# A hybrid attention layer on eight cores: one embedding-gate block moved from the last stage in among the key/value blocks

## The chip, the cores and the metric

One Trainium2 chip, all eight of its cores, one launch. Each core computes 128 of the 1024 query rows of one layer and needs no data of another core; every core reads nearly all the weights itself. The metric is the device time of the slowest core in microseconds, taken as the median of several executions. A core has TensorE (PE, matrix products), VectorE (DVE), ScalarE (ACT), GpSimd (POOL) and SyncE (SP), each with its own in-order instruction queue; SP issues the weight transfers here.

## The reference

The layer projects x (1024 x 2048) with one matrix, attends in two ways, gates both, projects out, adds a gated embedding and normalises:

```python
proj = x @ w_in + b_in
qa, ka, va, ga, qb, kb, vb, gb, qi, ki, wi = jnp.split(proj, SPLIT_IDX, axis=-1)
ya = chunk_relpos_attention(qa, ka, va, rel_bias)      # 8 heads, a band of 9 chunks of 64 keys
qb, kb, qi, ki = rope(qb), rope(kb), rope(qi), rope(ki)
yb = indexed_sparse_attention(qb, kb, vb, qi, ki, wi, topk)   # 8 heads, one key/value head, top 256 keys
y = jnp.concatenate([ya * jax.nn.silu(ga), yb * jax.nn.silu(gb)], axis=-1) @ w_out
ple = jax.nn.sigmoid(x @ w_pg + b_pg) * (p_i @ w_ple)
return layer_norm(ALPHA * x + y + ple, ln_g, ln_b)
```

The top 256 keys of a query are found by 32 rounds of "eight largest, then strike them out".

## The kernel before, in words

**Number format.** Every float32 matrix product is done as three: each operand is split into a rounded part (`_hi`) and the rest (`_lo`), and TensorE adds hi times hi, hi times lo and lo times hi. A weight **slab** is 128 partitions by 1024 columns (512 KB). SP loads it into one of five `raw` buffers; ScalarE rounds it into `slab_hi` (L792); VectorE (L928) or GpSimd (L578) subtracts to give `slab_lo`. Four split slots exist, and seven from block GB0 on, where the dead space of `x_hi`/`x_lo` serves as three more (so these splits are then named `x_hi` and `x_lo`). The splits run three slabs ahead of the product, later up to six ahead.

**Blocks.** The weights are worked off in the order of the list `BLOCKS`. A block fills one or two of four ring banks of PSUM.

- K0 to K7 and V0 to V7 (keys and values of the eight band heads): two slabs each, in eight steps, 12 matmuls per step (tiles of 384 and 256 columns). A slab lasts four steps, so these blocks ask little of the transfers and much of TensorE. GpSimd takes all their splits.
- QI, QA, QB (queries), GA, GB (gates), PG0 to PG3 (embedding gate): eight slabs, eight steps of six 512-column matmuls each. A slab lasts one step. GpSimd takes every third split, and from GB0 on every sixth.
- PLE0 to PLE3: the product p_i @ w_ple, one slab, one step. OA0 to OA3 and OB0 to OB3: the output projection, four slabs each; OB needs the results of the sparse heads.

"Light steps" below are those of all blocks but K and V.

**Stages between steps.** `make_schedule()` gives every other piece of work a step number, and each engine walks the same list in the same order: `evac` (VectorE adds the bias, L1005), `sigmoid` (ScalarE, with a table load), `gate` (VectorE; for PG it multiplies with the bank of PLE and adds ALPHA x), `block_turn` (TensorE transposes a block), and for each head h `scores`, `least` (VectorE, the row maximum, L1033), `exp`, `norm` (L1040), two `turn`s (transposes of the probabilities, split by ScalarE L798 and VectorE L934), `pv`, `pv_sum` (VectorE, L1044, L1045, and the gate product L1049), and for a sparse head `y_hi` (ScalarE) and `y_lo` (VectorE, L1184), which hand its result to OB. The 64 top-k passes (L1098, L1103) lie under K2 to K7. The eight sparse heads (8 to 15) begin eight steps after V7; `B_PERIOD` is their spacing in steps and `B_STAGES` the offset of each stage within a head. All heads share the one buffer `pv_sum`.

**The last stage** is everything behind V7: 83 light steps with the eight sparse heads laid over them. GpSimd rotates each QB block after its evacuation (L494 to L499), loads the bias rows, and issues the loads of `ln_g` and `ln_b` at step OA0.

Of the kernel before, what the change touches and what calls it, by code (L numbers as in the profile page):

```python
# [30 lines left out]
H_A = 8  # L31
# [41 lines left out]


BLOCKS = (["K0", "V0", "QI0", "QA0", "GA0", "K1", "V1", "K2", "V2", "GA1", "K3", "V3", "QA1",
           "K4", "V4", "PG0", "PLE0", "K5", "V5", "QB0", "K6", "V6", "K7", "V7", "GB0", "QB1", "GB1",
           "PG1", "PLE1", "PG2", "PLE2", "PG3", "PLE3"]
          + [f"OA{j}" for j in range(4)] + [f"OB{j}" for j in range(4)])
BIASED = [b for b in BLOCKS if b[:2] in ("QI", "QA", "QB", "GA", "GB", "PG")]

# [40 lines left out]

B_PERIOD = 55, 8
B_STAGES = {"scores": 0, "least": 1, "exp": 2, "norm": 3, "pv": 10, "pv_sum": 11, "y_hi": 13, "y_lo": 14}
B_TURNS = 6, 8

# [4 lines left out]
def make_schedule():  # L132
# [48 lines left out]
    for i in range(H_B):  # L181
        at = e + 8 + B_PERIOD[0] * i // B_PERIOD[1]

# [27 lines left out]
def turn_no(*stage):  # L211
    return TURNS.index(stage)
# [70 lines left out]
def build_program(nc, shapes):  # L283
# [86 lines left out]
    b_hi, b_lo, yb_hi, yb_lo = sem("b_hi"), sem("b_lo"), sem("yb_hi"), sem("yb_lo")  # L370
# [139 lines left out]
    with es, nc.Block() as block:  # L510
# [401 lines left out]
        def _(dve):  # L912
# [128 lines left out]

            def pv(h):
                dve.wait_ge(pv_ok, h + 1)
                ch.link(nc.vector.tensor_copy(pv_sum[:], pv_ps[:, P:2 * P]))  # L1044
                ch.link(nc.vector.tensor_tensor(pv_sum[:], pv_ps[:, 0:P], pv_sum[:], ALU.add))  # L1045
                dve.wait_ge(turn_read, turn_no("block_turn", g_block(h)) + 1)
                at = bass.ts(h % H_A, P)
                y = pv_sum[:] if h >= H_A else y_f[:, at]
                nc.vector.tensor_tensor(y, pv_sum[:], gate_t[:, at], ALU.mult).then_inc(y_ok, 1)  # L1049

            done = 0
            for step in SCHEDULE:
# [27 lines left out]
                elif what == "dots":  # L1080

                    h = step[1]
# [55 lines left out]
                elif what == "k_evac":  # L1138
                    h = step[1]
# [7 lines left out]
                elif what == "v_evac":  # L1147
                    h = step[1]
# [10 lines left out]
                elif what == "v_turn":  # L1159
                    _, h, r = step  # L1160
# [5 lines left out]
                elif what == "turn":  # L1166
                    _, h, r = step
# [8 lines left out]
                elif what == "norm":  # L1176
                    norm(step[1])
                elif what == "pv_sum":
                    pv(step[1])
                elif what == "y_lo":  # L1180
                    h = step[1]
                    dve.wait_ge(yb_hi, h - H_A + 1)
                    y_hi, y_lo = y_parts(h)
                    nc.vector.tensor_tensor(y_lo, pv_sum[:], f(y_hi), ALU.subtract).then_inc(yb_lo, 1)  # L1184
                elif what == "layer_norm":
                    ch.wait()
                    ch.link(nc.vector.bn_aggr(mean_var[:], stats[:]))
                    nc.vector.tensor_scalar(dev[:, 0:1], mean_var[:, 1:2], LN_EPS, None, ALU.add).then_inc(root_in, 1)
                    dve.wait_ge(ln_in, 32)

                    def centred(j):
                        at = bass.ts(j, COL)
                        ch.step(nc.vector.scalar_tensor_tensor(row[:, at], row[:, at], mean_var[:, 0:1], ln_g[:, at], ALU.subtract, ALU.mult))


                    centred(0)
                    dve.wait_ge(root_ok, 1)
                    ch.link(nc.vector.reciprocal(dev[:, 2:3], dev[:, 1:2]))
                    nc.vector.scalar_tensor_tensor(dev[:, 3:4], mean_var[:, 0:1], -1.0, dev[:, 2:3], ALU.mult, ALU.mult).then_inc(root_in, 1)
                    for j in range(LN_VECTOR):  # L1200
                        if j:
                            centred(j)
                        ch.wait()
                        at = bass.ts(j, COL)
                        nc.vector.scalar_tensor_tensor(row[:, at], row[:, at], dev[:, 2:3], ln_b[:, at], ALU.mult, ALU.add).then_inc(row_out, 1)
# [67 lines left out]
```

## Time and profile before

| | |
|---|---|
| median of 3 runs | 625.41 us (624.35 to 661.26) |
| profiled execution, its own time | 621.37 us |
| its span, core 3, the slowest | 619.6 us |
| cores of that execution | 611.1 to 619.6 us |
| TensorE busy in the span | 94% |
| VectorE, ScalarE, GpSimd busy | 71%, 47%, 31% |
| GB/s over the span | 180 |

The profiled execution is 4.0 us below the median. Its span runs from the first to the last instruction; 1.8 us of its time lie outside. Matmuls overlap one another in the records, so TensorE's busy share says that it was never long without one, not that it ran at its peak; the clock column says what fraction of the full clock it was granted.

### The profile page before, as it was taken

To read this page: it belongs to the slowest core of one execution; us is meant where nothing else is said; L and a number is where in the kernel's file an instruction comes from. 1 tells how busy PE (TensorE), PEld (TensorE's weight loads), DVE (VectorE), ACT (ScalarE), POOL (GpSimd) and SP (SyncE) were. 2 spreads that over 40 slices of the span, in tenths; PEclk is the share of its full clock that TensorE was granted. 3 is DMA by queue.
4 is the path that set the end of the run, shared out by engine and by line. 5 is a ranking of instruction groups with operands and counts; after the bars stand their busy time and mean duration, and the time that the engine had idled before them with its cause. 6 is when DMAs were issued, how large, how long until landed. Compare 5 with 4: busy or idle time off the path is not lost.

```text
span 619.6 us, 8488 instructions; the slowest of 8 cores (611.1 to 619.6 us)
## 1 busy us (share of the span) xinstructions
PE 579.5 (94%) x3292; PEld 529.1 (85%) x3292; DVE 437.7 (71%) x606; ACT 292.2 (47%) x392; POOL 191.5 (31%) x115
## 2 busy tenths in 40 slices
PE   6999899899999999999999999998888999998992
PEld 5989899678999989999899899997666888887781
DVE  3676652884545767858769765648987888877885
ACT  4555123576422253342452522216774778675650
POOL 2000702356333083172261393311143211123111
PEclk9999899999999999999999999999877888888887
DMA  8657683888213084294393463226886889898752
GB/s 202 195 190 260 186 211 102 269 274 271 69 35 112 34 237 163 68 227 140 121 237 115 146 207 112 77 86 182 255 259 186 187 232 295 203 314 270 265 154 68
DMA packets 32440, 111.74 MB, mean 180 GB/s; under 512 B 3872, under 2 KB 6064, under 8 KB 32016
## 3 DMA queue, kind: packets, MB, share of 16 engines
q1 hardware_dynamic: 30096, 102.32, 52.4%
q0 software_dynamic: 2304, 8.88, 8.2%
q8 instruction: 26, 0.43, 0.3%
q14 instruction: 14, 0.11, 0.1%
HBM read 110.13 MB, written 1.05 MB: 179 GB/s over the span
## 4 chain that ended last, share of the span: by engine, by line
PE 65%; DVE 15%; DMA 10%; ACT 6%; issue 4%; POOL 0%; SPq 0%; ACTq 0%; DVEq 0%
PE banks L617 59%; DMA raw<-in_w_slabs 6%; DVE slab_lo L928 5%; PE banks L701 3%; ACT slab_hi L792 3%; DMA raw<-in_x_t 3%; PE banks L772 2%; DVE x_lo L928 1%; DMA bias_row<-in_b_rows 1%; DVE prob_t L934 1%; ACT x_hi L792 1%; DVE pv_sum L1049 1%; PE banks L773 1%; ACT y_prob L880 1%; PE banks L743 1%
## 5 line engine op out<-in xcount | busy, mean ns | idle before, releaser
L578 POOL TENSOR_TENSOR slab_lo<-raw,slab_hi 128x1024 fp32r<-128x1024 f32 x59 | 146.2, 2485 | 342.6 <-ACT slab_hi L792 342.3
L792 ACT CAST slab_hi<-raw 128x1024 fp32r<-128x1024 f32 (+2 forms) x168 | 156.2, 946 | 93.3 <-DMA raw<-in_w_slabs 40.4
L928 DVE TENSOR_TENSOR slab_lo<-raw,slab_hi 128x1024 fp32r<-128x1024 f32 (+2 forms) x109 | 127.5, 1179 | 44.2 <-ACT slab_hi L792 31.5
L617 PE MATMUL banks<-x_hi,slab_hi 128*128 128x384 f32 (+1 forms) x512 | 121.8, 314 | 1.8 <-DVE masks_band L962 1.8
L617 PE MATMUL banks<-x_hi,slab_lo 128*128 128x384 f32 (+1 forms) x512 | 119.8, 310 | 0.0
L617 PE MATMUL banks<-x_lo,slab_hi 128*128 128x384 f32 (+1 forms) x512 | 119.8, 310 | 0.0
L617 PE MATMUL banks<-slab_hi,x_hi 128*128 128x512 f32 (+1 forms) x286 | 113.1, 395 | 4.4 <-POOL slab_lo L578 1.5
L617 PE MATMUL banks<-slab_hi,x_lo 128*128 128x512 f32 (+1 forms) x286 | 109.4, 383 | 0.0
L617 PE MATMUL banks<-slab_lo,x_hi 128*128 128x512 f32 (+1 forms) x286 | 109.1, 381 | 0.0
L617 PEld LDWEIGHTS banks<-x_hi,slab_hi 128*128 128x128 f32 x512 | 80.3, 189 | 2.9 <-issue 2.1
L617 PEld LDWEIGHTS banks<-x_hi,slab_lo 128*128 128x128 f32 x512 | 79.8, 189 | 0.0
L617 PEld LDWEIGHTS banks<-x_lo,slab_hi 128*128 128x128 f32 x512 | 79.8, 189 | 0.0
L617 PEld LDWEIGHTS banks<-slab_hi,x_hi 128*128 128x128 f32 x286 | 56.6, 198 | 14.0 <-POOL slab_lo L578 2.6
L617 PEld LDWEIGHTS banks<-slab_hi,x_lo 128*128 128x128 f32 x286 | 56.6, 198 | 8.9
L617 PEld LDWEIGHTS banks<-slab_lo,x_hi 128*128 128x128 f32 x286 | 56.8, 199 | 7.1
L928 DVE TENSOR_TENSOR x_lo<-raw,x_hi 128x1024 fp32r<-128x1024 f32 (+2 forms) x59 | 52.8, 918 | 6.0 <-ACT x_hi L792 5.7
L792 ACT CAST x_hi<-raw 128x1024 fp32r<-128x1024 f32 (+1 forms) x65 | 48.2, 774 | 12.2 <-DMA raw<-in_w_slabs 9.2
L798 ACT CAST prob_t<-banks 128x512 fp32r<-128x512 f32 (+1 forms) x34 | 17.3, 510 | 75.7 <-PE banks L701 75.7
L934 DVE TENSOR_TENSOR prob_t<-banks,prob_t 128x512 fp32r<-128x512 f32 (+1 forms) x34 | 20.1, 592 | 35.9 <-ACT prob_t L798 35.9
L1103 DVE MAX8 best<-score 128x8 f32<-128x1024 f32 x32 | 39.2, 1224 | 2.2 <-DVE block_row L1005 0.6
L1098 DVE MATCH_REPLACE8 score<-best,score 128x1024 f32<-128x1024 f32 x32 | 38.7, 1209 | 0.0
L617 PE MATMUL banks<-x_hi 128*128 128x512 f32 x82 | 36.9, 450 | 0.0
(183 smaller groups left out, 731.0 us busy)
## 6 DMA issues: line engine op xcount, KB each, us to landing
raw<-in_w_slabs SPq DMA_DIRECT2D x172, 512.0 KB, 5.3
raw<-in_x_t SPq DMA_DIRECT2D x15, 512.0 KB, 5.4
bias_row<-in_b_rows POOLq DMA_DIRECT2D x13, 256.0 KB, 7.1
raw<-in_w_first SPq DMA_DIRECT2D x16, 164.0 KB, 4.0
row<-in_x_own POOLq DMA_DIRECT2D x1, 1024.0 KB, 12.3
toeplitz<-in_toep POOLq DMA_DIRECT2D x8, 128.0 KB, 4.3
kv_b<-in_ln_g POOLq DMA_DIRECT2D x1, 1024.0 KB, 9.6
masks_band<-in_ln_b POOLq DMA_DIRECT2D x1, 1024.0 KB, 13.3
```

Of the source, the lines that this page charges most:

```text
L578: nc.gpsimd.tensor_tensor(l, raw[:, done % RAW, at], f(h), ALU.subtract).then_inc(pool_lo_ok, 1)
L617: last = nc.tensor.matmul(o, ll if p == 2 else lh, rl if p == 1 else rh, start=first and p == 0 and opens, stop=final and p == 2 and closes)
L701: last = nc.tensor.transpose(o, t, i)
L743: nc.tensor.matmul(s_ps[:, at], qi[odd][:, t, :], ki_hi[:, at], start=True, stop=False)
L772: nc.tensor.matmul(two(pv_ps[:, 0:2 * P]), vh, pt[:, i, :, :], start=i == 0, stop=False)
L773: last = nc.tensor.matmul(pv_ps[:, 0:P], vl, pt[:, i, 0, :], start=False, stop=i == tiles_of(h) - 1)
L792: last = nc.scalar.copy(h, raw[:, n % RAW, at])
L798: last = nc.scalar.copy(dst, src)
L928: last = nc.vector.tensor_tensor(l, raw[:, n % RAW, at], f(h), ALU.subtract)
L934: last = nc.vector.tensor_tensor(dst, src, f(h), ALU.subtract)
L1098: nc.vector.match_replace(out=score[:], in_to_replace=best[:], in_values=score[:], imm_value=TAKEN).then_inc(picked, 1)
L1103: nc.vector.max(best[:], score[:]).then_inc(picked, 1)
```

## The change

The list `BLOCKS` changes in two places. PG1 and PLE1, nine light steps, leave their place behind GB1 and stand between V5 and K6. QB0, eight light steps, stood there and now stands between V6 and K7. The last stage so has 74 steps instead of 83. The eight sparse heads keep their number and their first step, and are spaced 40/7 = 5.71 steps apart instead of 55/8 = 6.875. VectorE gets one more wait: a sparse head's `pv_sum` may overwrite the shared buffer only after the `y_lo` of the head before has read it.

```diff
@@ -73,8 +73,8 @@
 BLOCKS = (["K0", "V0", "QI0", "QA0", "GA0", "K1", "V1", "K2", "V2", "GA1", "K3", "V3", "QA1",
-           "K4", "V4", "PG0", "PLE0", "K5", "V5", "QB0", "K6", "V6", "K7", "V7", "GB0", "QB1", "GB1",
-           "PG1", "PLE1", "PG2", "PLE2", "PG3", "PLE3"]
+           "K4", "V4", "PG0", "PLE0", "K5", "V5", "PG1", "PLE1", "K6", "V6", "QB0", "K7", "V7", "GB0", "QB1", "GB1",
+           "PG2", "PLE2", "PG3", "PLE3"]
           + [f"OA{j}" for j in range(4)] + [f"OB{j}" for j in range(4)])
@@ -121,7 +121,7 @@
-B_PERIOD = 55, 8
+B_PERIOD = 40, 7
 B_STAGES = {"scores": 0, "least": 1, "exp": 2, "norm": 3, "pv": 10, "pv_sum": 11, "y_hi": 13, "y_lo": 14}
 B_TURNS = 6, 8
@@ -1041,6 +1041,8 @@
             def pv(h):
                 dve.wait_ge(pv_ok, h + 1)
+                if h > H_A:
+                    dve.wait_ge(yb_lo, h - H_A)
                 ch.link(nc.vector.tensor_copy(pv_sum[:], pv_ps[:, P:2 * P]))
```

How this moves instructions is shown at three places. First TensorE, at the end of the light steps behind V5. `ple_in` is p, the embedding input; the rows above it are the block's last two matmuls.

```order
 L617 MATMUL banks<-slab_lo,x_hi 128x512
 L617 MATMUL banks<-slab_hi,x_lo 128x512
+L617 MATMUL banks<-slab_hi,ple_in_hi 128x512
+L617 MATMUL banks<-slab_lo,ple_in_hi 128x512
+L617 MATMUL banks<-slab_hi,ple_in_lo 128x512
+L617 MATMUL banks<-slab_hi,ple_in_hi 128x512
+L617 MATMUL banks<-slab_lo,ple_in_hi 128x512
+L617 MATMUL banks<-slab_hi,ple_in_lo 128x512
 L617 MATMUL banks<-x_hi,slab_hi 128x384
 L617 MATMUL banks<-x_hi,slab_hi 128x256
```

The PLE1 step now stands ahead of K6. The eight steps before it read alike for QB0 and PG1; only the weights and what follows on the other engines differ.

Second ScalarE at the same place. L835 is the sigmoid of a gate block with its table load, L857 and L858 round the keys of head 6, L880 is the exponential of head 6.

```order
 L798 CAST v_hi<-banks 128x128
+L792 CAST slab_hi<-raw 128x1024 x5
+L835 ACT_TABLE_LOAD
+L835 ACTIVATE block_row<-block_row 128x512
+L792 CAST slab_hi<-raw 128x1024 x2
+L857 ACTIVATE k_hi<-banks,bias_cols 128x384
+L858 ACTIVATE k_hi<-banks,bias_cols 128x256
+L792 CAST slab_hi<-raw 128x1024
+L880 ACT_TABLE_LOAD
+L880 ACTIVATE y_prob,total<-banks,low 128x640
```

The sigmoid of PG1, with one table load ahead of it and one for the next exponential, now stands between the splits for K6.

Third VectorE near the end, from the evacuation of OA3 to that of OB0: the last head's sum (three rows), the split of slabs (L928), and the rest of the last head, which OB0 waits for. Before:

```order
L997 TENSOR_TENSOR row<-banks,row 128x512
L1044 COPY pv_sum<-banks 128x128
L1045 TENSOR_TENSOR pv_sum<-banks,pv_sum 128x128
L1049 TENSOR_TENSOR pv_sum<-pv_sum,gate_t 128x128
L928 TENSOR_TENSOR x_lo<-raw,x_hi 128x1024
L1184 TENSOR_TENSOR x_lo<-pv_sum,x_hi 128x128
L928 TENSOR_TENSOR x_lo<-raw,x_hi 128x1024 x2
L997 TENSOR_TENSOR row<-banks,row 128x512
```

And now (the line numbers are two higher):

```order
L997 TENSOR_TENSOR row<-banks,row 128x512
L1046 COPY pv_sum<-banks 128x128
L1047 TENSOR_TENSOR pv_sum<-banks,pv_sum 128x128
L1051 TENSOR_TENSOR pv_sum<-pv_sum,gate_t 128x128
L928 TENSOR_TENSOR slab_lo<-raw,slab_hi 128x1024 x2
L1186 TENSOR_TENSOR x_lo<-pv_sum,x_hi 128x128
L928 TENSOR_TENSOR x_lo<-raw,x_hi 128x1024
L997 TENSOR_TENSOR row<-banks,row 128x512
```

The last `y_lo` stands at the third step of OB0 instead of the second, and two slab splits lie between it and its sum instead of one.

## Rows read from the trace of the kernel before

**Rows 1.** The page's part 1: busy us, share of the span, instructions.

```profile
PE 579.5 (94%) x3292; PEld 529.1 (85%) x3292; DVE 437.7 (71%) x606; ACT 292.2 (47%) x392; POOL 191.5 (31%) x115
```

**Rows 2.** Cores: us from first to last instruction, and granted clock.

```profile
core 0: 611.3 us, clock 0.986
core 3: 619.6 us, clock 0.940
```

**Rows 3.** Busy time by stretch, core 3, cut where TensorE changes tile shape.

```profile
core 3: us, PE busy (x) PEld busy (x) DVE busy (x) ACT busy (x) POOL busy (x), PEclk, DMA share, GB/s
301.29:316.00 14.71, 14.36 (x72) 11.74 (x70) 13.21 (x14) 9.13 (x11) 9.51 (x5) 1.00 0.68 165
316.00:345.56 29.56, 29.56 (x204) 29.56 (x203) 21.69 (x32) 10.44 (x13) 7.16 (x4) 1.00 0.52 163
345.56:358.58 13.02, 13.02 (x65) 10.44 (x63) 11.86 (x13) 8.18 (x10) 7.74 (x5) 1.00 0.61 165
358.58:419.58 61.00, 61.00 (x422) 61.00 (x422) 36.12 (x56) 14.79 (x22) 25.14 (x17) 1.00 0.36 116
419.58:607.90 188.32, 174.85 (x779) 145.34 (x777) 154.42 (x189) 121.21 (x145) 41.66 (x26) 0.83 0.78 230
540.00:560.00 20.00, 18.68 (x85) 15.69 (x85) 12.68 (x19) 12.86 (x16) 4.39 (x4) 0.81 0.99 315
```

**Rows 4.** TensorE's waits, core 3, 303 to 421 us: total, times, longest.

```profile
PE banks L701 <- DVE prob_t L934: 0.3, 1, 0.3
```

**Rows 5.** The same view from 420 to 608 us, the two longest.

```profile
PE banks L701 <- DVE prob_t L934: 7.5, 4, 2.9
PE banks L701 <- DVE y_prob L1040: 2.1, 1, 2.1
```

**Rows 6.** VectorE groups, 420 to 606 us: count, busy us, mean ns, idle before.

```profile
L928 DVE TENSOR_TENSOR slab_lo<-raw,slab_hi 128x1024 fp32r<-128x1024 f32 x39 | 53.1, 1368 | 16.0 <-ACT slab_hi L792 15.9
L1049 DVE TENSOR_TENSOR pv_sum<-pv_sum,gate_t 128x128 f32<-128x128 f32 x8 | 8.5, 1067 | 0.3
L1005 DVE TENSOR_TENSOR block_row<-banks,bias_row 128x512 f32<-128x512 f32 x6 | 4.1, 684 | 1.8 <-PE banks L617 1.8
L1121 DVE SCALAR_TENSOR_TENSOR row<-row,block_row 128x512 f32<-128x512 f32 x3 | 2.9, 950 | 0.1
```

**Rows 7.** Two of these lines one by one: min/median/max ns.

```profile
L928 DVE TENSOR_TENSOR slab_lo<-raw,slab_hi x39: 1208/1221/3391, 419.6 to 596.8; 128x1024 fp32r<-128x1024 f32 x39
L1049 DVE TENSOR_TENSOR pv_sum<-pv_sum,gate_t x8: 291/768/2470, 471.6 to 583.6; 128x128 f32<-128x128 f32 x8
```

**Rows 8.** GpSimd's splits, 420 to 606 us, same columns.

```profile
L578 POOL TENSOR_TENSOR slab_lo<-raw,slab_hi 128x1024 fp32r<-128x1024 f32 x7 | 17.2, 2450 | 88.3 <-ACT slab_hi L792 88.3
L578 POOL TENSOR_TENSOR x_lo<-raw,x_hi 128x1024 fp32r<-128x1024 f32 x6 | 15.3, 2558 | 52.2 <-ACT x_hi L792 52.2
```

**Rows 9.** The chain of waits at full load: start us, us, what.

```profile
493.91 3.15 PE banks L617 x12
```

**Rows 10.** DMA issues: count, KB each, median us to landing.

```profile
raw<-in_w_slabs SPq DMA_DIRECT2D x172, 512.0 KB, 5.3
```

**Rows 11.** The rounding rest of heads 8 and 15: start us, us.

```profile
476.69 0.28 DVE L1184 TENSOR_TENSOR x_lo<-pv_sum,x_hi 128x128 fp32r<-128x128 f32 x1
588.55 0.29 DVE L1184 TENSOR_TENSOR x_lo<-pv_sum,x_hi 128x128 fp32r<-128x128 f32 x1
```

**Rows 12.** Two row evacuations eight steps apart in the first phase.

```profile
134.09 0.68 DVE L1005 TENSOR_TENSOR block_row<-banks,bias_row 128x512 f32<-128x512 f32 x1
150.19 0.68 DVE L1005 TENSOR_TENSOR block_row<-banks,bias_row 128x512 f32<-128x512 f32 x1
```

**Rows 13.** The evacuation of PG0, with the idle time before it.

```profile
319.55 0.69 DVE L1005 TENSOR_TENSOR block_row<-banks,bias_row 128x512 f32<-128x512 f32 x1 [4.24 <-DMA bias_row<-in_b_rows]
```

**Rows 14.** Head 15's gate product, and TensorE's wait for its rest.

```profile
583.63 2.47 DVE L1049 TENSOR_TENSOR pv_sum<-pv_sum,gate_t 128x128 f32<-128x128 f32 x1
588.89 0.55 PE L617 MATMUL banks<-slab_hi,x_hi 128*128 128x512 f32 x1 [1.04 <-DVE x_lo L1184]
```

## Prediction

> **What bounds the kernel now.** I read the page's busy shares first [rows 1]: TensorE is at 94%, which says only that it seldom stood without a matmul. The cores come next [rows 2]: core 3, the slowest, had a mean clock of 0.940, while core 0 with 0.986 ended 8.3 us earlier. So part of the end depends on the clock that the last stage is granted.
>
> The stretches say the rest [rows 3]. Its boundaries are the moments at which TensorE changes from 512-column tiles (light steps) to 384-column ones (K and V) and back: 301.29 is the start of PG0, 316.00 that of K5, 345.56 that of QB0, 358.58 that of K6, 419.58 that of GB0, and 607.90 the end of the last product. From 301 to 420 us the clock is 1.00 and TensorE is busy in all but 0.35 us; its only wait there lasts 0.3 us [rows 4]. VectorE has much room under K and V (36.12 of 61.00 us) and the transfers run at 116 to 165 GB/s. **The middle is bound by TensorE alone.** In the last stage, 188.32 us, no engine is full: VectorE 154.42 us (82%), transfers at 230 GB/s (share 0.78), TensorE at clock 0.83 and with its waits for VectorE's work on the probabilities, 7.5 and 2.1 us [rows 5]. From 540 to 560 us the transfers are full (share 0.99, 315 GB/s) while VectorE falls to 12.68 of 20 us. **Three resources share the last stage, at nearly the same price per step**, and the change takes nine of its 83 steps to the place where only one of them is used.
>
> **What the middle gains.** After the change the stretch behind V5 is PG1 with PLE1. PG0 with PLE0 is its twin in the trace of before: same steps, same band head's transposes and product under it, 14.71 us. Then K6 and V6, 29.56 us like K5 and V5; then QB0, 13.02 us as now; then K7 and V7, 29.56 us. Sum 86.85 us. Now it is QB0 13.02 and K6 to V7 61.00, sum 74.02 us [rows 3]. **Added: 12.8 us.** (61.00 - 2 x 29.56 = 1.88 us is head 6's part, which goes under QB0, and 48 matmuls in the remaining 11.14 us make 0.232 us each; 54 of these would be 12.5 us. I take 12.8.)
>
> Other work that moves there, at nothing: six slab splits of VectorE and three of GpSimd instead of QB0's six and two; PG1's evacuation (0.68 us), its product, and the sum onto the row (0.95 us) [rows 6]; the sigmoid with its table loads. The cover is VectorE's idle time, 24.9 us between 358.58 and 419.58, and ScalarE's 46 us in the same row [rows 3]. The twin had all of this in front of K5, and K5 with V5 stayed at 29.56 of 29.56 us busy. Its evacuation waited 4.24 us for the bias row [rows 13] without costing TensorE anything, since the bank is needed only blocks later. Without this cover the sigmoid would delay the rounding of K6's last bank, which stands behind it on ScalarE. QB0's rotation on GpSimd keeps about 19 steps until its transpose behind V7, and the splits for K7 stand ahead of it. SP only issues the same transfers in another order.
>
> **What the last stage loses, priced by each resource.** Nine slabs of 512 KB leave [rows 10]; the rule of every sixth leaves GpSimd 12 of the 74 splits instead of 14 of 83, so VectorE has seven fewer.
>
> - VectorE: 7 x 1.221 us at the median [rows 7] = 8.5; PG1's evacuation 0.68, the product with PLE1 about the same, the sum 0.95, together 2.3 [rows 6]. GpSimd's splits also lengthen VectorE's work. The gate product takes 0.291 us at least and 1.067 us in the mean, up to 2.47 us; 8 x 0.776 = 6.2 us too long. The 39 slab splits are 0.147 us above their median in the mean, 5.7 us [rows 6, 7]. Over the 13 splits of GpSimd in that stretch [rows 8] this is 0.9 us each; two fewer, 1.8 us. Sum 12.6 us. At the busy share of 82% that is 15.4 us of stage.
> - Transfers: 9 x 524,288 bytes at the full rate of 315 GB/s [rows 3] = 15.0 us.
> - TensorE at its lower clock here: 12 matmuls in 3.15 us [rows 9], 0.2625 us each; 54 make 14.2 us. On a core at full clock, 54 x 0.232 = 12.5 us.
>
> The Trainium skill (GPSIMD Engine Reference, section 1. Specifications) says that GpSimd shares its SBUF interfaces with VectorE, with contention where a VectorE instruction has two SBUF inputs; by that rule the trace agrees, up to 2.47 us for 0.291. Did the rule not hold, the saving in VectorE's work would be 10.8 us, not 12.6. The skill (HBM Reference, section Specifications (TRN2)) gives a core about 358 GB/s when its neighbour streams as well; an estimate by that page is 13.2 us for the nine slabs. No stretch here reaches that rate.
>
> **I take 15.0 us**, since the stretch changes its bound between the three and their prices lie at 14.2, 15.0 and 15.4. The bounds are 12.6 us (VectorE's work alone, no idle time saved) and 20.4 us (9/83 of 188.32, if a step takes its full share of waits and heads with it).
>
> **The heads move closer.** Their work is unchanged. Seven spacings lie between the rests of heads 8 and 15, 111.9 us or 16.0 us each [rows 11]. At 1.16 steps less per spacing I expect about 14.
>
> **The end.** Head 15's rest now has one light step less of slack before OB0 wants it. Before, TensorE waited 1.04 us there, in part because the gate product took 2.47 us beside a split of GpSimd [rows 14]. On the other side, ScalarE's rounding of that head no longer holds back a slab split. One step is 6 x 0.2625 = 1.6 us, the upper bound; -0.5 us, half the present wait, is the lower. I take 0. **The new wait** for `yb_lo` names an instruction that stands earlier in VectorE's own queue, with at least two steps between; behind it stand the head's sum and then slab splits. It costs a semaphore check, taken as 0.
>
> **Sum.** +12.8 - 15.0 + 0 = -2.2 us: span 617.4, profiled time 619.2 us. The median of before stands 4.0 us above its profiled execution; I keep that distance, 625.41 - 2.2 = **623.2 us**. With the late saving from 12.6 to 15.4 and the end up to +1.6, the likeliest case alone spans 622.8 to 627.2 us.
>
> **Rivals.**
> - *The stage shrinks by its mean step*: 20.4 us saved, -7.6 us, 617.8 us. For it: the heads' early part from 420 to 480 us is full of mutual waits. Against: the heads are work that stays, and only steps go. Chance 0.15.
> - *The light steps in the middle are fed too slowly.* Two light stretches now follow each other after 16 heavy steps. In the first phase eight light steps took 16.1 us [rows 12], 2.0 us each against 1.39 in the middle. Nine at that rate add 5.5 us: 628.7 us. Against: the twin had one wait of a third of a microsecond. Chance 0.13.
> - *Slower: the heads set the pace.* If each sparse head needs its 16 us from start to the next head's start, because scores, maximum, exponential, norm and transposes wait for each other across three engines, then closer spacing in steps gives none in time, and the last stage keeps its 188 us. The time rises by the whole 12.8 us, to 638.2 us. It decides at the spacing of the rests: about 8.1 of the nine removed steps lie between the first and the last, so above 14.3 us the stage gives back less than the middle takes (12.8 x 8.1/9/7 = 1.65 us under 16.0). For it: the waits for probabilities are the longest. Against: `scores` waits only for the previous exponential, which stands two steps on. Chance 0.07.
> - *The change moves nothing that counts*, both ends trade evenly: 625.4 us. Chance 0.03.
>
> **How the numbers follow.** Forecast 0.62, the rest as named. The range of 8 in 10 takes the first two rivals and the likeliest case's ends, not the slow rival: 617 to 630 us. 2% is 12.5 us, about what a measurement of this kernel can tell from no change. Faster by more would need 25 us out of the last stage, above every bound: 0.03. Slower by more is the slow rival and the edge beyond it, which reaches 637.9 us only if almost nothing comes back: 0.05. Within 2%: 0.92.
>
> **What would show each step.** The stretch behind V5 at 14.7 us and TensorE busy through to V7, whose end comes 12.8 us later, near 432.4. A last stage of about 173 us with VectorE near 142 us busy and the clock as granted. Rests of heads about 14 us apart. TensorE's wait in OB0 between 0.5 and 2.6 us. I am wrong if the middle shows waits for slabs, if the spacing of the rests stays at 16 us, or if the last stage gives over 18 us. A clock that differs between the two profiles in the last stage would shift core 3 by several microseconds for a reason outside the change; the cores at the same clock are then to be compared.

## The result and the profile after

The changed kernel took a median of 629.39 us against 624.35 us for the kernel before on the same chip, five runs each: ratio 1.0069, 95% interval 1.0047 to 1.0092. **It is 0.7% slower, 4.3 us, where 2.2 us less was forecast.** All ratios, and the microseconds worked out from them, go by the fast runs alone, since some runs of every kernel fall into a slower state of the chip (here one of five on each side, 672.14 and 661.26 us). Timed a second time the change gave 1.0048 (1.0029 to 1.0067), 3.0 us. The time lies in the range of 617 to 630 us and within 2%, but the sign of the forecast was wrong.

The first line of the page (core 0, the slowest of this execution) and three of the cores of the changed kernel, which answer to [rows 1, 2]:

```profile
PE 570.0 (91%) x3292; PEld 515.2 (82%) x3292; DVE 439.7 (70%) x604; ACT 293.1 (47%) x392; POOL 199.3 (32%) x117
core 0: 627.7 us, clock 0.975
core 2: 612.8 us, clock 0.976
core 3: 623.3 us, clock 0.972
```

The cores lie 15 us apart at the same clock, so one core proves little. Stretches of core 3, with the columns of [rows 3], cut at the same changes of tile shape: PG1 with PLE1, K6 with V6, QB0, K7 with V7, and the last stage:

```profile
core 3: us, PE busy (x) PEld busy (x) DVE busy (x) ACT busy (x) POOL busy (x), PEclk, DMA share, GB/s
349.41:364.26 14.85, 14.52 (x71) 11.55 (x69) 12.84 (x15) 9.27 (x12) 10.17 (x6) 1.00 0.68 231
364.26:393.94 29.68, 29.68 (x203) 29.68 (x204) 19.93 (x30) 10.47 (x13) 10.36 (x5) 1.00 0.40 129
393.94:410.02 16.08, 13.46 (x65) 10.36 (x63) 11.39 (x15) 8.16 (x11) 7.68 (x5) 1.00 0.64 207
410.02:439.71 29.69, 29.69 (x204) 29.69 (x204) 13.97 (x20) 7.36 (x10) 13.98 (x10) 1.00 0.34 114
439.71:611.60 171.89, 149.72 (x725) 121.93 (x723) 140.78 (x177) 109.66 (x133) 41.52 (x25) 0.95 0.71 225
```

Three of the four middle stretches came as forecast (14.7, 29.6, 29.6 us). **QB0 took 16.08 us at full clock with TensorE busy for 13.46**; it took 13.02 us before [rows 3]. The same cuts on all eight cores, as means in us (the first column is where the light steps behind V5 begin, the second the sum of the stretches from there to GB0):

```
                      start   middle   last stage   VectorE busy in it
before                345.6    73.9      184.3        154.7
before, again         345.7    73.9      184.1        155.4
changed               347.5    89.6      170.9        143.6
changed, again        344.8    89.6      171.9        143.1
```

The middle grew by 15.7 us in both profiles of the change, not by 12.8. QB0 alone grew from 13.0 to 15.4 and 15.5 us in the mean of the cores, so 2.4 to 2.5 us; the rest lies in the three other stretches. The last stage gave back 13.4 and 12.4 us (against 184.3), not 15.0. What remains is the start: up to V5 both kernels do the same work in the same order, yet the start lay at 341.4 to 352.4 us over the cores of the first profile, and at 341.7 to 348.7 in the second. With it, 15.7 - 13.4 + 1.9 = 4.2 us and 15.7 - 12.4 - 0.8 = 2.5 us, beside the 4.3 and 3.0 us timed. Two profiles of one kernel differ by up to 1 us (the change) or 2.3 us (one below) in the last stage's mean, so smaller differences there mean nothing.

TensorE's waits on core 3, first from 340 to 440 us, then from 440 to 612 us, total, times, longest, answering to [rows 4, 5]:

```profile
PE banks L617 <- POOL slab_lo L578: 1.6, 2, 1.3
PE banks L617 <- DVE slab_lo L928: 1.1, 1, 1.1
PE banks L701 <- DVE prob_t L934: 0.3, 1, 0.3
...
PE banks L701 <- DVE prob_t L934: 7.6, 3, 5.8
PE banks L701 <- DVE gate_t L1139: 3.2, 1, 3.2
```

Before, only the 0.3 us stood in the middle. Now TensorE waits there for splits. The timeline of core 3 in QB0 shows where (start us, us, engine, what, and in brackets the idle time before it and its releaser):

```profile
394.77 1.21 DVE L928 TENSOR_TENSOR slab_lo<-raw,slab_hi 128x1024 fp32r<-128x1024 f32 x1
396.79 2.39 POOL L578 TENSOR_TENSOR slab_lo<-raw,slab_hi 128x1024 fp32r<-128x1024 f32 x1 [13.79 <-ACT slab_hi L792]
397.02 3.24 DVE L928 TENSOR_TENSOR slab_lo<-raw,slab_hi 128x1024 fp32r<-128x1024 f32 x1
400.31 0.50 PE L617 MATMUL banks<-slab_hi,x_hi 128*128 128x512 f32 x1 [1.05 <-DVE slab_lo L928]
406.47 1.05 ACT L792 CAST slab_hi<-raw 128x1024 fp32r<-128x1024 f32 x1 [3.08 <-DMA raw<-in_w_slabs]
407.60 4.74 POOL L578 TENSOR_TENSOR slab_lo<-raw,slab_hi 128x1024 fp32r<-128x1024 f32 x2 [1.75 <-ACT slab_hi L792]
410.02 0.55 PE L617 MATMUL banks<-x_hi,slab_hi 128*128 128x384 f32 x2 [1.26 <-POOL slab_lo L578]
```

The first row is the split of QB0's third slab. The fourth follows on VectorE at 397.02, after head 6's pieces, and beside it GpSimd splits the fifth. The fourth takes 3.24 us there instead of the median's 1.22 [rows 7], and TensorE, due for it at 399.26, stands for 1.05 us; each of the eight cores has this wait, 1.03 to 1.07 us. The lower three rows are K7's first slab: ScalarE waited for its load until 406.47, GpSimd splits it at 407.60, and TensorE waits another 1.26 us at K7's start. There are five `raw` buffers, so this load needs the one that the late split of the fourth slab left at 400.26; that the two waits are one chain fits these times and was not tested by itself.

Which slab goes to GpSimd is a rule on the slab's running number (`n % 3 == 2` ahead of GB0, `n % 6 == 2` behind). The change did not edit it, but renumbered the slabs. Counted within its block, QB0's GpSimd slabs were the third and sixth; now they are the **second, fifth and eighth**. PG1 has its third and sixth and PLE1's own slab. In the last stage GpSimd began with the second slab, and now begins with the fifth. (The second slab's split started ahead of GB0, so 13 of its 14 splits lay within the stage before; now all 12 do.)

The last stage's groups on core 3 (count, busy us, mean ns, idle before), for VectorE [rows 6] and GpSimd [rows 8], and the eight rests of heads (min/median/max ns, first and last start), which answer to [rows 11]:

```profile
L928 DVE TENSOR_TENSOR slab_lo<-raw,slab_hi 128x1024 fp32r<-128x1024 f32 x34 | 47.6, 1406 | 15.1 <-ACT slab_hi L792 14.9
L1051 DVE TENSOR_TENSOR pv_sum<-pv_sum,gate_t 128x128 f32<-128x128 f32 x8 | 4.8, 606 | 0.3
L578 POOL TENSOR_TENSOR slab_lo<-raw,slab_hi 128x1024 fp32r<-128x1024 f32 x8 | 20.3, 2532 | 70.7 <-ACT slab_hi L792 70.7
L578 POOL TENSOR_TENSOR x_lo<-raw,x_hi 128x1024 fp32r<-128x1024 f32 x4 | 11.2, 2812 | 53.3 <-ACT x_hi L792 53.3
...
L1186 DVE TENSOR_TENSOR x_lo<-pv_sum,x_hi x8: 280/285/288, 500.6 to 593.9; 128x128 fp32r<-128x128 f32 x8
```

The heads did come closer: (593.9 - 500.6)/7 = 13.3 us, against 16.0 before and "about 14" forecast.

### The profile page after: what moved, and what is told of

Same layout as the page of the kernel before. It is cut to its first block, busy times and chain, and to the rows that moved or that the text cites. A ratio compares the mean times of both kernels' runs of the same rounds, so it can differ in the third digit from the quotient of the medians.

```text
span 627.7 us, 8495 instructions; the slowest of 8 cores (612.8 to 627.7 us)
## 1 busy us (share of the span) xinstructions
PE 570.0 (91%) x3292; PEld 515.2 (82%) x3292; DVE 439.7 (70%) x604; ACT 293.1 (47%) x392; POOL 199.3 (32%) x117
## 3 DMA queue, kind: packets, MB, share of 16 engines
HBM read 110.13 MB, written 1.05 MB: 177 GB/s over the span
## 4 chain that ended last, share of the span: by engine, by line
PE 57%; DVE 20%; DMA 10%; issue 5%; ACT 5%; POOL 2%; SPq 0%; ACTq 0%; DVEq 0%
PE banks L617 52%; DMA raw<-in_w_slabs 8%; DVE slab_lo L928 6%; DVE x_lo L928 3%; DMA raw<-in_x_t 3%; PE banks L701 3%; ACT slab_hi L792 2%; POOL slab_lo L578 2%; PE banks L772 1%; DVE prob_t L934 1%; ACT x_hi L792 1%; DVE banks L1033 1%; ACT prob_t L798 1%; DVE score L1093 1%; DVE row L1207 0%
## 5 line engine op out<-in xcount | busy, mean ns | idle before, releaser
L578 POOL TENSOR_TENSOR slab_lo<-raw,slab_hi 128x1024 fp32r<-128x1024 f32 x63 | 154.6, 2461 | 334.3 <-ACT slab_hi L792 334.1
L792 ACT CAST slab_hi<-raw 128x1024 fp32r<-128x1024 f32 (+2 forms) x173 | 162.0, 948 | 108.8 <-DMA raw<-in_w_slabs 50.8
L928 DVE TENSOR_TENSOR slab_lo<-raw,slab_hi 128x1024 fp32r<-128x1024 f32 (+2 forms) x110 | 136.0, 1245 | 44.9 <-ACT slab_hi L792 31.2
L617 PE MATMUL banks<-slab_hi,x_hi 128*128 128x512 f32 (+1 forms) x296 | 116.4, 393 | 6.9 <-DVE slab_lo L928 4.5
L617 PE MATMUL banks<-slab_hi,x_lo 128*128 128x512 f32 (+1 forms) x296 | 111.6, 377 | 0.0
L617 PE MATMUL banks<-slab_lo,x_hi 128*128 128x512 f32 (+1 forms) x296 | 111.6, 377 | 0.0
L928 DVE TENSOR_TENSOR x_lo<-raw,x_hi 128x1024 fp32r<-128x1024 f32 (+2 forms) x56 | 48.0, 884 | 6.1 <-ACT x_hi L792 6.1
L792 ACT CAST x_hi<-raw 128x1024 fp32r<-128x1024 f32 (+2 forms) x60 | 43.3, 752 | 7.8 <-PE banks L617 4.4
L701 PE MATMUL banks<-ident,y_prob 128*128 128x128 f32 x144 | 24.7, 282 | 10.7 <-DVE x_lo L934 4.1
```

Source lines behind the costliest of these rows:

```text
L578: nc.gpsimd.tensor_tensor(l, raw[:, done % RAW, at], f(h), ALU.subtract).then_inc(pool_lo_ok, 1)
L617: last = nc.tensor.matmul(o, ll if p == 2 else lh, rl if p == 1 else rh, start=first and p == 0 and opens, stop=final and p == 2 and closes)
L701: last = nc.tensor.transpose(o, t, i)
L792: last = nc.scalar.copy(h, raw[:, n % RAW, at])
L928: last = nc.vector.tensor_tensor(l, raw[:, n % RAW, at], f(h), ALU.subtract)
```

## The experiments

There were sixteen more runs, five of them repeats of a kernel. Every ratio is to the kernel before in the same session. "Means" are over the eight cores of one profile, as above. The diffs are cut to the lines that matter.

### The kernel before and the heads' spacing

**before_again** is the kernel before, unedited.

> The kernel before once more, unchanged. Ratio 1.000 within 0.003. It shows what one profile can't: how much the cores' progress up to QB0 (345.6 us on core 3 of the first profile, 343.4 to 348.7 over the cores) differs between executions of the same program. Theory 'chance' (part of the 4.3 to 5 us is a slower first phase of the changed kernel's profile, where nothing was changed: 341.4 to 352.4 us): the spread here is as wide, over 8 us. Rival: the first phase stays within 343 to 349 us, and then the reordered weights do reach it.

Ratio 0.9996 (0.9969 to 1.0024); its means are in the table above. The spread of the start, 341.6 to 349.7 us over its cores, is the kernel's own.

**density_only** takes only the second half of the change, on the kernel before:

```diff
-B_PERIOD = 55, 8
+B_PERIOD = 40, 7
@@ in pv(h), ahead of pv_sum's copy
+                if h > H_A:
+                    dve.wait_ge(yb_lo, h - H_A)
```

> The kernel before with the heads' spacing of 40/7 steps and the wait on yb_lo alone, block order as before. Theory 'collisions' (closer heads put several transposes into one step, each waits for VectorE's reading of the one before, and the last stage gives back less than its work): slower than before by 1 to 4 us, and the waits of 5.8 and 3.2 us on transposes that the changed kernel shows appear here too. Rival 'middle' (all of the loss is in the middle): within 0.5 us of before, or faster.

Ratio 0.9972 (0.9945 to 0.9998). The last stage of core 3:

```profile
420.85:609.00 188.15, 164.35 (x779) 133.30 (x777) 151.67 (x188) 120.54 (x144) 42.83 (x26) 0.94 0.81 231
```

Means 74.0 and 184.1 us, as before, with rests 13.3 to 13.9 us apart. **Neither the closer heads nor the new wait costs anything that shows.** That leaves the moved blocks. One thing to keep: VectorE was busy for only 150.5 us of the stage here, against 154.7 and 155.4 before, and the stage was as long. Less work for VectorE doesn't shorten it by itself.

### Why QB0 took three microseconds more

**qb0_stays** swaps the two light blocks, so that QB0 keeps its old place and PG1 with PLE1 stand between V6 and K7. The queries of the sparse heads are wrong in it, since PG1's rows take QB0's place in a shared buffer too early; the amount of work is unchanged.

```diff
-"PG1", "PLE1", "K6", "V6", "QB0", "K7"
+"QB0", "K6", "V6", "PG1", "PLE1", "K7"
```

> As the changed kernel, but QB0 stays between V5 and K6, and PG1 with PLE1 stands between V6 and K7. GpSimd still takes slabs 2, 5 and 8 of the second light block. Theory 'GpSimd's turn' (the second stretch is 1.7 us too long because the rule of every third slab falls on three slabs of that block, the last one included): the first stretch 13.0 us, the second 14.7 plus 1.4 us, total as the changed kernel, 627 to 629 us. Rival 'QB0 late' (QB0's later place hurts by itself, by its rotation on GpSimd beside K7 and its transpose right behind V7): 2 us faster than the changed kernel, and the wait for x_lo of QB0's transpose behind V7 gone.

Core 3, QB0 and then PG1 with PLE1, columns as above:

```profile
342.54:355.54 13.00, 13.00 (x65) 10.62 (x64) 11.11 (x13) 8.09 (x10) 8.90 (x5) 1.00 0.63 181
385.11:399.79 14.68, 14.53 (x71) 11.56 (x69) 11.37 (x14) 8.08 (x10) 10.42 (x5) 1.00 0.67 188
```

Nine steps between V6 and K7 in 14.68 us: the place between the heavy blocks is not to blame, and the transfers feed it. Middle 87.0 us, 2.7 less than the change; ratio 1.0000 (0.998 to 1.0021). The expectation had miscounted: in this order GpSimd takes the third and sixth slab of both QB0 and PG1 (and PLE1's), and the second, fifth and eighth of neither. So this run moves the splits and QB0's place at once and doesn't tell the two apart. It pointed at the splits, and the next three kernels move only those, with the change's order of blocks.

**pool_place** gives GpSimd the third and sixth slab of each light block in the middle:

```diff
+    if b in ("PG1", "PLE1", "QB0"):
+        return n - FIRST_SLAB[b] in (2, 5)
```

> As the changed kernel, but in PG1, PLE1 and QB0 GpSimd takes the third and sixth slab of the block and no other, as it did in QB0 before. Theory 'GpSimd's turn': the middle shrinks by 2.0 to 2.5 us (QB0's stretch from 14.7 to 13.0, PLE1's step from 1.7 to 1.4), and the time falls by as much, to 626 to 627 us. Rival (the wait is for the transfers behind two light stretches): both stretches stay as they are, the time 628 to 629 us.

> e4 again. Middle 86.7 us, last stage 172.4 us, ratio 1.000: with the middle mended the move is worth nothing while GpSimd splits in the last stage.

Ratios 1.0000 (0.9976 to 1.0024) and, again, 0.9998 (0.9977 to 1.0018); middle 86.7 and 86.5 us; last stage 172.4 and 172.2 us. PG1 with PLE1, QB0 and the last stage on core 0:

```profile
343.23:357.57 14.34, 14.34 (x72) 11.75 (x70) 12.82 (x15) 8.13 (x11) 8.17 (x4) 1.00 0.71 210
387.14:400.19 13.05, 13.05 (x66) 10.62 (x64) 11.09 (x13) 8.08 (x10) 9.06 (x5) 1.00 0.64 183
429.75:599.22 169.47, 150.34 (x725) 123.05 (x723) 144.58 (x177) 109.47 (x133) 41.47 (x25) 0.94 0.72 228
```

QB0 is back at 13.05 us in its later place, so the place by itself costs nothing. It took 13.0 us on every core of the repeated profile; in the first, cores 2 and 3 took 13.6 and 13.8 us, with a wait of 0.5 and 0.6 us for K7's first slab. PLE1's slab on VectorE saves another 0.3 us of PG1 with PLE1. The timeline of core 3 at QB0's start (line numbers are two higher here) shows the difference:

```profile
388.66 2.41 POOL L580 TENSOR_TENSOR slab_lo<-raw,slab_hi 128x1024 fp32r<-128x1024 f32 x1 [18.34 <-ACT slab_hi L794]
390.57 2.72 DVE L930 TENSOR_TENSOR slab_lo<-raw,slab_hi 128x1024 fp32r<-128x1024 f32 x2
```

GpSimd splits the third slab at QB0's first matmul, 388.62 us. VectorE is so free of it and begins the fourth 1.95 us after QB0's start, where the changed kernel begins it 3.08 us after (397.02 - 393.94) and beside GpSimd. Two of its splits together, fourth and fifth, take 2.72 us, until 393.29, and TensorE waits for neither.

**pool_2_5** and **pool_3_6_8** take the three slabs apart. Each gives QB0's slabs to GpSimd as named and leaves PG1 and PLE1 as in the change:

```diff
+    if b == "QB0":
+        return n - FIRST_SLAB[b] in (1, 4)       # second and fifth
+        return n - FIRST_SLAB[b] in (2, 5, 7)    # third, sixth and eighth
```

> As the changed kernel, but of QB0's eight slabs GpSimd takes the second and fifth, and VectorE the eighth (in the changed kernel GpSimd takes 2, 5 and 8). Theory 'second slab' (its split by GpSimd stands beside VectorE's split of the first, which then takes 3.2 us for 1.2, and TensorE waits 1.0 us): QB0's stretch stays at 14.7 us where the transfers are in time. Rival 'eighth slab' (2.4 us of splitting right ahead of K7): it falls to about 13.7 us or less, and the outliers of 15.3 to 16.8 us go.

> As the changed kernel, but in QB0 GpSimd takes slabs 3, 6 and 8. Theory 'second slab': the stretch is 13.0 to 13.3 us, as with 3 and 6 alone. Rival 'eighth slab': it stays over 14 us, with TensorE waiting for GpSimd's split.

QB0 on core 3, first with second and fifth, then with third, sixth and eighth:

```profile
386.36:401.02 14.66, 13.29 (x65) 10.38 (x64) 13.16 (x14) 9.11 (x11) 5.36 (x4) 1.00 0.61 217
...
394.17:407.46 13.29, 13.16 (x66) 10.43 (x64) 10.90 (x12) 8.08 (x10) 10.54 (x6) 1.00 0.66 187
```

Over the cores 14.66 to 16.99 us and 13.25 to 13.6 us; middle 89.9 and 87.7 us; ratios 1.0034 (1.0015 to 1.0053) and 1.0008 (0.9988 to 1.0027). **The pair of second and fifth costs 1.6 us and more, without the eighth; the eighth costs 0.3 us.** Of the pair the second slab's own split is early enough: GpSimd had ended it 13.79 us before the fifth's, in the bracket above, which also takes away the reason that the expectation gave. By the timeline what hurts is the fifth on GpSimd beside the fourth, and the third on VectorE ahead of it; a kernel with only one of the two slabs on GpSimd did not run. Where QB0 takes 16 to 17 us, the late load for K7 comes on top.

### Why the last stage gave back less than 15 us

**late_none** adds to pool_place that GpSimd splits nothing in the last stage; **late_third** that it splits every third slab there; **late_offset** that its every sixth slab is counted from the second one on, as it fell before the change:

```diff
-        return n % 6 == 2
+        return False                        # late_none
+        return n % 3 == 2                   # late_third
+        return (n - LATE_SLAB) % 6 == 1     # late_offset
```

> As e4 (slabs 3 and 6 in the middle), and GpSimd splits no slab in the last stage; VectorE splits all 74. Its work grows by 12 x 1.22 = 14.6 us and loses up to the 18 us by which its instructions there exceed their shortest durations. Theory 'the stage follows VectorE's work one for one, with some 29 us idle': VectorE 140 to 147 us, the last stage 169 to 176 us, 2 us on either side of e4. Theory 'GpSimd's help is what carries the stage': 8 us slower or more. Rival 'transfers set the stage': no change at all, within 0.5 us.

> e7 again, on one chip with e15 and e16. Middle 86.7 us, last stage 166 us, ratio to before 0.989.

> As e4, and GpSimd splits every third slab of the last stage instead of every sixth, about 24 instead of 12. VectorE's work shrinks by 14.6 us and grows by about 1.4 us for each more split beside it, 17 us. Theory 'one for one': VectorE about 146 us, the stage 2 to 3 us longer than in e4, or more where TensorE waits for a split of 2.5 us with the lead used up. Rival 'VectorE's instruction count is what binds': 5 us faster or more.

> As e4, with GpSimd's every sixth slab of the last stage counted from its second slab, as in the kernel before (slabs 2 and 8 of GB0, 6 of QB1, ...), not from its fifth. Theory 'place': the last stage falls from 172.4 to about 170 us. Theory 'presence' (any split of GpSimd beside VectorE's closer work costs): 171.5 to 173 us, no gain.

The last stage on core 0, in the order none, third, offset:

```profile
429.53:597.69 168.16, 148.71 (x725) 121.75 (x723) 141.18 (x189) 109.05 (x133) 10.65 (x12) 0.95 0.80 228
...
429.37:601.41 172.04, 148.78 (x725) 120.35 (x723) 140.34 (x165) 109.60 (x133) 72.59 (x37) 0.96 0.75 225
...
435.34:608.33 172.99, 151.91 (x725) 123.61 (x723) 138.99 (x177) 109.06 (x133) 41.12 (x24) 0.93 0.71 222
```

Means, with the splits that GpSimd does within the stage:

```
              ratio (95%)                middle   last stage   VectorE busy   GpSimd splits
late_third    1.0071 (1.0048-1.0095)      86.6      175.8         142.2           24
pool_place    1.0000 (0.9976-1.0024)      86.7      172.4         143.3           12
late_offset   0.9942 (0.9914-0.9969)      86.5      170.5         138.1           12
late_none     0.9893 (0.9865-0.992)       86.7      165.9         141.1            0
  again       0.9915 (0.988-0.9949)       86.6      168.1         141.4            0
```

The gain of late_none was foreseen by none of its three theories. Without GpSimd's twelve splits VectorE does twelve more (x189 for x177 instructions) and still has 2 us *less* busy time. One of its groups in late_none on core 0, the gate products one by one, and its slab splits on the same core:

```profile
L1053 DVE TENSOR_TENSOR pv_sum<-pv_sum,gate_t x8: 291/292/294, 477.3 to 577.0; 128x128 f32<-128x128 f32 x8
...
L930 DVE TENSOR_TENSOR slab_lo<-raw,slab_hi 128x1024 fp32r<-128x1024 f32 x42 | 52.3, 1258 | 11.4 <-ACT slab_hi L794 11.1
```

No gate product takes over 294 ns, where one took 2470 ns before [rows 7]. Summed over all VectorE instructions of the last stage, the time above the shortest of the same line and shape was, in the mean of the cores, 19.4 us before (13 GpSimd splits), 14.5 in density_only (13), 19.5 in the change (12), 13.6 in late_offset (12) and 3.2 in late_none. A split of GpSimd so costs VectorE about (19.5 - 3.2)/12 = 1.36 us in the change and 0.87 us in late_offset; it depends on what it meets. Doing the split itself costs VectorE 1.22 us. late_third, with twice as many, is slower by 3.4 us of stage, the other side of the same test. VectorE's busy time alone doesn't rank these kernels: late_offset has the lowest, yet its stage is longer than late_none's. A split on GpSimd also takes twice as long, 2.4 us for 1.22, so TensorE gets that slab later; how much of the 1% is this delay and how much VectorE's lengthened work, no run separates.

**before_late_none** is the kernel before with the same `return False` in the last stage, so that the two orders of blocks are compared with no GpSimd split in it:

> The kernel before, where GpSimd splits no slab in the last stage. Theory 'beside' (a split of GpSimd costs VectorE more than it takes from it, whatever the block order): the last stage falls from 184 us by 6.5 us as from e4 to e7, the time by 1%. It also tells what the moved block is worth without that contention: if the stage of this kernel is longer than e7's 165.9 us by more than the 12.6 us that the middle takes, the move pays there. Theory 'one for one': 11 us of VectorE's work, 165.9 + 12 = 178 us, so the move still pays nothing. Rival 'share': 180 us or more, the move pays 2 us or more.

> e9 again. Middle 74.0 us, last stage 180.6 us, ratio 0.992. Theory 'the move pays 2 us once GpSimd is out': e14 is 0.003 under this one. Rival: no difference beyond 0.001.

Ratios 0.992 (0.9895 to 0.9944) and 0.9901 (0.9866 to 0.9937), beside 0.9893 and 0.9915 in the new order. The last stage on core 0 of the repeated pair, old order and then new:

```profile
416.82:596.86 180.04, 157.56 (x779) 128.85 (x777) 152.26 (x201) 121.16 (x145) 10.47 (x13) 0.96 0.81 241
...
432.72:600.37 167.65, 149.21 (x725) 122.04 (x723) 141.19 (x189) 108.95 (x133) 10.66 (x12) 0.95 0.77 229
```

Means 180.6 and 180.0 us against 165.9 and 168.1: 13.3 us given back, for 12.6 us taken in the middle (74.0 to 86.6). **With no GpSimd split in the last stage, the move changes nothing that can be measured**; the intervals leave room for a difference of about 2 us either way.

### How far it goes

**light_none** takes GpSimd's splits out of the middle's light blocks too; **none_denser** is late_none with the heads at 36/7 = 5.14 steps:

```diff
+    if b in ("PG1", "PLE1", "QB0"):
+        return False                        # light_none
-    return kind(b) in "KV" or n % 3 == 2
+    return kind(b) in "KV"
@@
-B_PERIOD = 40, 7
+B_PERIOD = 36, 7                            # none_denser
```

> As e7, and GpSimd splits no slab of any light block, only those of K and V. VectorE has room in the middle (about 40% idle under K and V). Theory 'beside': the middle stays at 86.5 us or gains up to 0.5, the first phase may gain a little; total equal to e7 or 1 us less. Rival 'rate' (in a light block VectorE alone, 1.22 us per slab plus the block's other work in 1.36 us per step, falls behind): each of the light stretches grows by 1 us or more, the total by 3 to 5 us.

> As e7 with the heads 36/7 = 5.14 steps apart. As e2 showed no effect of the spacing on the last stage, within 1 us of e7. Theory 'collisions': slower by 2 us or more.

light_none: 0.9905 (0.9882 to 0.9927), middle 87.2, last stage 168.2 us. The middle loses 0.5 us; GpSimd's help there is worth next to nothing. (It also drops GpSimd's splits in the light blocks of the first phase; the start lay at 343.9 us.) none_denser: 0.9939 (0.9921 to 0.9957), last stage 169.9 us. By the ratios, still closer heads are 1.5 to 2.9 us slower than in late_none, where no effect was expected; the intervals of none_denser and of late_none's repeat overlap.

**after_again** is the changed kernel once more, beside the others of its session:

> The changed kernel once more. Middle 88.6 to 92.5 us by core as in its first profile, last stage 169 to 173 us. If the first phase's part of its 4.3 us was chance, its ratio to before is now about 1.005 (2.9 us of middle, 0.7 us of the rest) rather than 1.007.

1.0048 (1.0029 to 1.0067), with the means in the first table. The means suggest that part of the first measurement's 4.3 us was a late start. The best kernels are light_none (617.20 us), late_none (617.26 and 618.09 us) and before_late_none (617.81 and 617.45 us), 1% under the kernel before, and nothing tells them apart.

## Why the prediction was wrong, by its steps

- **Bounds of the two places.** Right in the middle on core 3: clock 1.00 throughout, K6 with V6 and K7 with V7 29.7 us each, PG1 with PLE1 14.85. With the splits well placed (pool_place, again) the middle took 86.5 us for the 86.85 worked out.
- **"Other work that moves there, at nothing: six slab splits of VectorE and three of GpSimd instead of QB0's six and two."** This step failed: the middle grew by 15.7 us instead of 12.8, and pool_place, which changes only who splits which slab there, takes 2.9 to 3.1 us of it back. The prediction's own sign of being wrong, waits for slabs in the middle, came true. The cover named was VectorE's idle time summed over 61 us. What counts is when each split starts against the step that wants it. The three slabs of GpSimd were counted for PG1 with PLE1; that QB0's own would change, from third and sixth to second, fifth and eighth, was not looked at. The price was in the rows already used, a VectorE split of up to 3391 ns and a gate product of 2470 ns [rows 7]; it was charged to the last stage alone. The twin's PG0 had the first, fourth and seventh slab, so it was no twin in this respect.
- **"I take 15.0 us."** Too much; 12.4 to 13.4 in the change, 11.9 in pool_place, 13.3 without GpSimd's splits. The term is mis-sized. VectorE's work fell by 154.7 - 143.6 = 11.1 us (12.3 between the repeated runs, 155.4 and 143.1), near the 12.6 worked out. The division by the busy share of 82% took it that idle time shrinks with the work, and it hardly did: 29.6 and 28.7 us before, 27.3 and 28.8 us after. Of the prices at hand the lower bound, 12.6 us, came nearest. What keeps the idle time there is open. On core 3 about half of it stands ahead of slab splits and ends with ScalarE's rounding, 15.9 of 33.9 us before [rows 3, 6] and 14.9 of 31.1 now. Nor does the stage simply follow VectorE's work, as density_only shows. That the prices of transfers and TensorE agreed with 15.4 made it look safer than it was. The sum also counted two GpSimd splits fewer, where the stage itself holds one fewer, 12 for 13. The rule of the Trainium skill (GPSIMD Engine Reference, section 1. Specifications) that GpSimd and VectorE contend for SBUF where a VectorE instruction has two SBUF inputs was used there for 1.8 us; by that rule the trace agrees, with 3.24 us for 1.22.
- **The heads.** Right, 13.3 us apart for about 14, and at no cost. The rival that would have them set the pace is refuted by the spacing, by the stage's 171 us, and by density_only's 13.3 to 13.9 us.
- **The end.** Right at 0: TensorE waited 0.6 us on core 3 for the last rest instead of 1.04 [rows 14], and from the last product to the end it is 11.8 us on core 3 in both kernels.
- **The rival "fed too slowly"** came close in size (628.7 us) and had the place, two light stretches after 16 heavy steps. That is luck, since its mechanism, starved steps at 2.0 us each in both stretches, was not what happened: qb0_stays has the same two stretches and is at 87.0 us. "The stage shrinks by its mean step" (20.4 us) is refuted by every profile.
- **The median.** The before kernel's 4.0 us between profile and median held for its first session only; its later medians were 623.3 to 625.1 us. The profiled execution of the change took 629.48 us beside a median of 629.39.

With GpSimd's slabs kept where they stood within QB0 and the last stage (late_offset), the move gave 0.9942, 3.6 us less, nearer to the forecast of 0.4% than the change itself. Timed in the same session, pool_place took 3.1 us more (623.18 us for 620.10, and the intervals don't overlap), so the slabs that the rule now picks in the last stage cost time as well. By the profiles this can't be placed: the stage's mean is only 1.7 to 1.9 us under pool_place's, within what two profiles differ by. It isn't the forecast's proof either: VectorE's idle time is 32.4 us there, and with no GpSimd split in the last stage of either order the move gained nothing. Whether the old order would gain as much from another choice of the same number of slabs was not tried.

## What to carry to other kernels

A rule that picks work by a running number is moved by every reordering ahead of it: list which items it picks before and after, and check their starts against the steps that want them, not the sum of idle time. When work leaves a stage with several resources, count the busiest engine's work that goes and leave its idle time in place until a row shows that the idle time belongs to that work. Even then it is an estimate: here two kernels with 4 to 5 us less of that work had a stage that was the same or only 2 us shorter. Before tuning where a helper engine works, try the kernel without it.

## What the runs showed of the hardware

VectorE's gate products and slab splits, which compute from two SBUF tiles, stood still while a split on GpSimd (128x1024, float32) ran. This is the GpSimd row beside head 15's gate product of [rows 14], which began 0.06 us later and took 2.47 us instead of 0.29 [rows 7]:

```profile
583.57 2.39 POOL L578 TENSOR_TENSOR slab_lo<-raw,slab_hi 128x1024 fp32r<-128x1024 f32 x1 [11.00 <-ACT slab_hi L792]
```

On the eight cores of the kernel before, 52 gate products (L1049) began under a GpSimd split. All 52 ended 0.14 to 0.16 us behind it, however early they began. Of 157 slab splits of VectorE that began so, 156 ended 1.08 to 1.09 us behind it. QB0's fourth slab is one of these in the changed kernel: GpSimd ends at 399.18 us, VectorE at 400.26. The sum in L1045, which takes one of its two inputs from PSUM, took 0.29 us in all 45 such cases. So what one GpSimd split costs depends on when the next such instruction begins, up to 2.2 us (2.47 for 0.29), and in the last stage it came to about what the split relieves VectorE of. Twelve fewer of them made VectorE's busy time 2 us shorter, though it did twelve splits more, and the kernel 1% faster.

The granted clock in the last stage was 0.83 on core 3 of one profile of the kernel before [rows 3] and 0.93 to 0.96 in all last stages shown here. Core 3 took 188.32 us at 0.83, and 188.15 us at 0.94 in density_only, with the same slabs. A stage of that length so doesn't need the low clock. That the clock cost nothing isn't shown: cores 2 and 3, both at 0.83, were the slowest of that profile, with 187.5 and 188.2 us beside 180.6 to 185.4.
